# Two-layer-norm hybrid block on eight cores: the MoBA values projected first, and the feed-forward weights loaded earlier

## The chip, the cores and the metric

The kernel runs on 8 cores of one Trainium2 chip, four on each die. Every core does the same program on its own 64 rows of the output and its own window of the input. The metric is the time of one execution on the device, in microseconds (us), taken by the slowest core; lower is better. TensorE multiplies, VectorE (DVE in the profile), ScalarE (ACT) and GpSimd (POOL) do the element-wise work, and SyncE (SP) issues all the loads.

## What is computed

The reference is one decoder block with three token mixers side by side. Sequence 512, width 1024, heads of 64, feed-forward width 2816, all float32.

```python
proj = x @ w_in
fq, fk, fv, ff, mq, mk, mv, lx, lg = split(proj)
y_fox  = fox_attention(fq, fk, fv, cumsum(log_sigmoid(ff + b)))   # 6 heads, causal, decay bias
y_moba = moba_attention(mq, mk, mv)                               # 6 heads, top-3 past blocks + own block
h      = rglru(conv4(lx))                                         # 256 channels, linear recurrence
y      = rmsnorm_per_head(concat(y_fox, y_moba, gelu(lg) * h))
x      = layer_norm(ALPHA * x + y @ w_out)
x      = layer_norm(ALPHA * x + (silu(x @ w_gate) * (x @ w_up)) @ w_down)
```

With 512 positions all past blocks are among the chosen three, so the kernel runs both attentions as causal attention over the whole window.

## The kernel before

Each core holds the 512-position window `x` transposed, and needs keys, values and the recurrence over the whole window, but queries and everything after attention for its own 64 rows only.

All weights are streamed once. They are cut into units of 128 x 1024 (512 KB; a values unit has 780 or 768 columns, about 390 KB). Their order is the list `units`: x in four units (`X`), the recurrence's input projection (`LX`, 2), queries with gate (`QG`, 8), keys per pair of heads (`K`, 6; pairs 0 to 2 are MoBA, 3 to 5 FoX), MoBA values (`VM`, 4), FoX values (`VF`, 4), the output projection (`O`, 8), then gate/up (`GU`, 44) and down (`DN`, 22) of the feed-forward. SyncE issues one transfer per unit in this order, on one queue, and waits before each until its place in memory is free. A table built at the top hands out places: 17 in `raw`, then 5 in `raw_late` (free once the recurrence is done, `lru_done`), 8 in `raw_more` (the memory of `x_hi` and `x_lo`), 7 in `raw_last` (the attention's memory, `pv_done`), 8 in `raw_parts` (the memory of `w_hi` and `w_lo`) and one in `raw_early`. `OPENS` says at which point of the list each of these is opened.

The products before the softmax run in float32r with a split in two: ScalarE copies a unit to its high part (`w_hi`, the helper `high`), VectorE or GpSimd subtracts to make the low part (`w_lo`, the helper `low`), and TensorE makes three products per chunk: hi x hi, hi x lo, lo x hi. There are four slots for such parts. Keys, the recurrence's input and the values are made this way; queries, output projection and feed-forward use plain float32.

TensorE, ScalarE, VectorE and GpSimd each run a list of calls written out by hand; the order of a list is the order on the engine, and semaphores tie the lists together. The attention works on one pair of heads at a time. `score(p)` makes the logits; VectorE adds the mask and takes the maximum (`mask_scores`); ScalarE takes the exponential (`exponentials`); VectorE divides by the sum (`normalise`); TensorE transposes (`transpose_p`) and multiplies by the values (`probs_times_values`). `k_high`/`k_low` split a pair's keys, `square`, `mean_square`, `rms` and `norm` are the head-wise normalisation. In between stand pieces of the next pairs' `keys` on TensorE. The recurrence (`conv`, `gate`, the exponentials into `a_t` and `th`, `Sqrt`, the scan `recur`) and the forget gate (`ffz`, `ff_log`, `suffix_sums`, `turn_sums`) stand among these. After the output projection (`mix`) come a layer norm, with 50 idle transposes on TensorE (`warm_up`), and the feed-forward, whose tiles of 512 hidden columns each take 8 `GU` and 4 `DN` units.

Of the kernel before, what the change touches and what calls it, by code (L numbers as in the profile page):

```python
# [10 lines left out]
P = 128  # L11
S = 512
# [31 lines left out]
def hymba_rows(nc, x_t, x_own, w_lx, w_qg, w_k, w_vm, w_vf, w_o, w_gu, w_dn, par_in_d, gate_d, kmask_d, valid_d, ln_d,  # L44
# [45 lines left out]
    def low_on_pool(u):  # L90
        kind, n = u[:2]
        return kind in ("VM", "VF")
# [118 lines left out]
    B_QG, B_QT = 2, 7  # L211
# [109 lines left out]
    OPENS = {("K", MOBAP + 1): [1], ("O", 0): [2], ("GU", 1): [3, 4]}  # L321
    place, uses = {}, {}
# [3 lines left out]
    for u in units:  # L326
        if u[:2] == ("GU", 0):
            place[u[:2]], uses[u[:2]] = FIRST[-2], (1, None)
            continue
        before = None  # L330
        if not free:
            for home in OPENS.pop(held[0], []):
                free += range(FIRST[home], FIRST[home + 1])
# [6 lines left out]
        held.append(u[:2])  # L340

# [13 lines left out]

    part_place, part_before = [], []
    free_parts, held_parts = list(range(SLOTS)), []
    for w, u in enumerate(split):
        before = None
        if not free_parts:  # L360
            before = held_parts.pop(0)
            free_parts.append(part_place[before])
        part_place.append(free_parts.pop(0))
        part_before.append(before)
        held_parts.append(w)
# [45 lines left out]
    def _(sp):  # L411
        def load(u):
            before = uses[u[:2]][1]
            if u[:2] == ("GU", 0):

                sp.wait_ge(pv_done, MOBAP)
            elif uses[u[:2]][0] == 1 and place[u[:2]] >= FIRST[4]:

                sp.wait_ge(unit_used, number["O", YT - 1] + 1)
            elif uses[u[:2]][0] == 1 and place[u[:2]] >= FIRST[3]:  # L420

                sp.wait_ge(pv_done, PAIRS)
            elif uses[u[:2]][0] == 1 and place[u[:2]] >= FIRST[2]:

                sp.wait_ge(unit_used, number["VF", DC // 2 - 1] + 1)
            elif uses[u[:2]][0] == 1 and place[u[:2]] >= FIRST[1]:

                sp.wait_ge(lru_done, LT)
# [39 lines left out]
    def _(pool):  # L468
# [34 lines left out]
        for i in range(DC // 2):  # L503
            low("VM", i)
# [842 lines left out]
```

## Time and profile before

| what | value |
|---|---|
| median of 3 runs | 220.04 us (219.05 to 220.12) |
| the profiled execution | 219.94 us |
| its slowest core, first to last instruction | 218.2 us (core 3) |
| the other cores | 212.8 to 217.8 us |
| mean granted TensorE clock, core 3 | 0.938 |
| HBM read | 54.57 MB |
| busy share PE / DVE / ACT / POOL | 91% / 37% / 28% / 10% |

The profile shows one execution on its slowest core. PE stands for TensorE's matmuls and PEld for its weight loads; a float32 matmul shows as two rows. PEclk is the granted share of TensorE's full clock. Times in a view are counted from the start of the core's span, which is 1.7 us shorter than the execution's own time.

### The profile page before, as it was taken

What the parts mean: (1) busy time and instruction counts of PE and PEld (TensorE: products, weight loads), DVE (VectorE), ACT (ScalarE), POOL (GpSimd) and SP (SyncE); (2) the same over time, 40 slices, a digit from 0 to 9 for tenths busy, and PEclk for the clock granted to TensorE, in tenths of its full rate; (3) what the DMA queues carried; (4) which work ended last, traced back from release to release, by engine and by line L of the source; (5) the groups of instructions that cost most, each with busy time, mean ns of one, the idle gap of its engine ahead of it and who ended that gap; (6) DMA issues with size and microseconds to landing.
All of it is one profiled execution on the core that took longest, in us unless ns stands there. A gap on an engine that the chain in (4) does not pass through costs nothing.

```text
span 218.2 us, 2792 instructions; the slowest of 8 cores (212.8 to 218.2 us)
## 1 busy us (share of the span) xinstructions
PE 199.3 (91%) x1113; PEld 137.8 (63%) x1113; DVE 79.9 (37%) x163; ACT 61.6 (28%) x109; POOL 21.6 (10%) x29
## 2 busy tenths in 40 slices
PE   6399969999999999999999999999999999988760
PEld 6377417789988787778899549776365554624210
DVE  0486019957953569763100327010101010010125
ACT  2571133949791525336210233000000000000110
POOL 7300008510000003033030000000000000000000
PEclk9879986999999999999999999998889898899996
DMA  6999999999930000189998699999999999999801
GB/s 129 297 314 339 334 330 329 333 294 325 337 116 0 0 0 3 49 192 297 347 324 330 166 303 299 323 334 271 258 390 299 332 360 330 337 330 344 314 29 48
DMA packets 16349, 55.02 MB, mean 252 GB/s; under 512 B 2000, under 2 KB 2256, under 8 KB 16336
## 3 DMA queue, kind: packets, MB, share of 16 engines
q1 hardware_dynamic: 16336, 54.84, 78.5%
q8 instruction: 9, 0.15, 0.3%
q14 instruction: 4, 0.03, 0.0%
HBM read 54.57 MB, written 0.26 MB: 251 GB/s over the span
## 4 chain that ended last, share of the span: by engine, by line
PE 70%; DMA 17%; SPq 5%; DVE 5%; ACT 1%; issue 1%; DVEq 0%
PE psum L1241 18%; PE psum L1059 10%; DMA raw<-in_w_k 9%; DMA raw_more<-in_w_dn 8%; PE psum L1044 5%; PE psum L1046 5%; PE psum L1045 5%; PE psum L995 5%; PE psum L997 5%; PE psum L996 5%; SPq L437 4%; PE psum L1005 3%; PE psum L1114 2%; PE psum L1138 2%; PE psum L1102 1%; PE psum L1250 1%
## 5 line engine op out<-in xcount | busy, mean ns | idle before, releaser
L995 PE MATMUL psum<-x_hi,w_hi 128*128 128x512 f32 x56 | 23.9, 427 | 2.4 <-DVE w_lo L380 2.4
L380 POOL TENSOR_TENSOR w_lo<-raw,w_hi 128x780 fp32r<-128x780 f32 (+1 forms) x8 | 15.7, 1973 | 87.9 <-ACT w_hi L521 87.9
L1241 PE MATMUL psum<-raw,x_t 128*64 128x256 f32 x168 | 22.2, 413 | 1.0 <-DMA raw<-in_w_gu 1.0
L997 PE MATMUL psum<-x_hi,w_lo 128*128 128x512 f32 x56 | 22.8, 407 | 0.0
L996 PE MATMUL psum<-x_lo,w_hi 128*128 128x512 f32 x56 | 22.7, 406 | 0.0
L1044 PE MATMUL psum<-w_hi,x_hi 128*128 128x390 f32 (+1 forms) x64 | 22.5, 352 | 0.0
L1046 PE MATMUL psum<-w_hi,x_lo 128*128 128x390 f32 (+1 forms) x64 | 21.6, 338 | 0.0
L1045 PE MATMUL psum<-w_lo,x_hi 128*128 128x390 f32 (+1 forms) x64 | 21.6, 338 | 0.0
L690 ACT ACTIVATE silu<-psum 128x256 f32<-128x256 f32 (+1 forms) x6 | 2.2, 366 | 66.9 <-PE psum L1250 66.9
L1241 PEld LDWEIGHTS psum<-raw,x_t 128*64 128x64 f32 x168 | 12.9, 147 | 9.3 <-issue 2.0
L521 ACT ACTIVATE w_hi<-raw 128x1024 fp32r<-128x1024 f32 (+2 forms) x16 | 15.1, 947 | 10.8 <-DMA raw<-in_w_k 6.9
L968 DVE COPY gu_rows<-psum 128x512 f32<-128x512 f32 (+1 forms) x6 | 3.9, 648 | 29.5 <-PE psum L1241 29.5
L995 PEld LDWEIGHTS psum<-x_hi,w_hi 128*128 128x128 f32 x56 | 11.0, 196 | 5.8 <-issue 3.5
L976 DVE TENSOR_TENSOR hid<-psum,silu 128x256 f32<-128x256 f32 (+1 forms) x6 | 2.4, 402 | 33.3 <-ACT silu L690 33.3
L380 DVE TENSOR_TENSOR w_lo<-raw,w_hi 128x1024 fp32r<-128x1024 f32 x8 | 9.8, 1223 | 12.0 <-ACT w_hi L521 11.9
L1059 PE MATMUL psum<-raw_more,hid 128*64 128x512 f32 x40 | 10.9, 648 | 1.9 <-DMA raw_more<-in_w_dn 1.7
L997 PEld LDWEIGHTS psum<-x_hi,w_lo 128*128 128x128 f32 x56 | 10.8, 194 | 2.7
L1045 PEld LDWEIGHTS psum<-w_lo,x_hi 128*128 128x128 f32 x64 | 12.1, 188 | 0.6 <-issue 0.5
L1044 PEld LDWEIGHTS psum<-w_hi,x_hi 128*128 128x128 f32 x64 | 12.1, 188 | 0.6 <-issue 0.5
L996 PEld LDWEIGHTS psum<-x_lo,w_hi 128*128 128x128 f32 x56 | 11.0, 197 | 2.1
L1005 PE MATMUL psum<-ident 128*128 128x128 f32 x72 | 10.4, 316 | 1.9 <-POOL ident L483 1.9
L1046 PEld LDWEIGHTS psum<-w_hi,x_lo 128*128 128x128 f32 x64 | 12.1, 188 | 0.0
(170 smaller groups left out, 275.8 us busy)
## 6 DMA issues: line engine op xcount, KB each, us to landing
raw<-in_w_gu SPq DMA_DIRECT2D x21, 512.0 KB, 17.7
raw_more<-in_w_dn SPq DMA_DIRECT2D x10, 512.0 KB, 18.4
raw<-in_w_qg SPq DMA_DIRECT2D x8, 512.0 KB, 15.2
raw<-in_w_o SPq DMA_DIRECT2D x8, 512.0 KB, 18.3
raw_late<-in_w_gu SPq DMA_DIRECT2D x8, 512.0 KB, 14.1
raw<-in_w_k SPq DMA_DIRECT2D x6, 512.0 KB, 15.9
raw_last<-in_w_gu SPq DMA_DIRECT2D x6, 512.0 KB, 18.8
raw<-in_w_dn SPq DMA_DIRECT2D x5, 512.0 KB, 19.3
```

What stands on the lines that cost most here:

```text
L380: engine.tensor_tensor(part(w_lo, w), raw_of(split[w]), f32(part(w_hi, w)), ALU.subtract)\
L437: sp.dma_start(raw_of(u), u[2]).then_inc(raw_in[place[u[:2]]], 16)
L521: nc.scalar.activation(part(w_hi, w), raw_of(split[w]), ACT.Copy).then_inc(w_hi_done, 1)
L995: nc.tensor.matmul(dst, part(w_hi, w)[:, at], x_hi[:, c, :], start=c == 0, stop=False)
L996: nc.tensor.matmul(dst, part(w_hi, w)[:, at], x_lo[:, c, :], start=False, stop=False)
L997: last = nc.tensor.matmul(dst, part(w_lo, w)[:, at], x_hi[:, c, :], start=False, stop=c == DC - 1)
L1005: nc.tensor.transpose(psum[:, B_T, 0:P], ident[:, :], ident[:, :])
L1044: nc.tensor.matmul(dst, x_hi[:, c, rows], part(w_hi, w)[:, at], start=c == 0, stop=False)
L1045: nc.tensor.matmul(dst, x_hi[:, c, rows], part(w_lo, w)[:, at], start=False, stop=False)
L1046: last = nc.tensor.matmul(dst, x_lo[:, c, rows], part(w_hi, w)[:, at], start=False, stop=c == DC - 1)
L1059: last = nc.tensor.matmul(psum[rows_of(h), bank, :], rows, halves[:, h], start=first, stop=last_one)
L1241: last = nc.tensor.matmul(psum[rows_of(h), B_GU + t % 2, side * FB:(side + 1) * FB], x1_t[:, c, :], tile[:, at:at + FB], start=c == 0, sto ...
```

## The change

1. **Order of the units.** `X0 VM0 X1 VM1 X2 LX0 X3 LX1 VM2 VM3 K0 QG0..7 K1..5`, where it was `X0 LX0 X1 X2 X3 LX1 QG0..7 K0 VM0..3 K1..5`. The smaller transfers (gates, masks, `x_res`) move along.
2. **TensorE's list.** First `VM0` and `VM1` (as `first_values`), then `LX0`, `LX1`, `VM2`, `VM3`, with the gates between, then `K0`, the queries, and a regular loop per pair: five chunks of the next keys, transposes, the last three chunks, mean square, score, probabilities times values. The forget gate's sums move ahead of the first score. `VF0` moves behind `score(4)`, with `transpose_p(4)` now behind `VF0`.
3. **The other lists** follow: the low parts of `VM` move from GpSimd to VectorE; the whole recurrence, both scans included, moves ahead of the low part of the queries; GELU moves behind that; `exponentials(4)` and the split of the last keys now stand ahead of `rms(3)`.
4. **Loads.** `raw_more` and `raw_parts` open in four steps of four places, each when one `VF` unit has been used, instead of after all of `VF` and after the output projection. `GU0`, which waited at the head of the feed-forward's loads for the third pair's `pv_done`, moves behind the load that takes `VF2`'s place. The first layer norm's parameters follow it.
5. **Warm-ups.** 38 transposes instead of 22 at the start, and 38 instead of 50 in the layer norm.

```diff
-    units = [("X", 0, x_t[0], D), ("LX", 0, w_lx[0], D)]
-    units += [("X", i, x_t[i], D) for i in range(1, ST)]
-    units += [("LX", t, w_lx[t], D) for t in range(1, LT)]
+    units = []
+    for i in range(2):
+        units += [("X", i, x_t[i], D), ("VM", i, w_vm[i], 2 * VMCOLS)]
+    for t in range(LT):
+        units += [("X", 2 + t, x_t[2 + t], D), ("LX", t, w_lx[t], D)]
+    units += [("VM", i, w_vm[i], 2 * VMCOLS) for i in range(2, DC // 2)]
+    units += [("K", 0, w_k[0], D)]
     units += [("QG", c, w_qg[c], D) for c in range(DC)]
-    units += [("K", 0, w_k[0], D)]
-    units += [("VM", i, w_vm[i], 2 * VMCOLS) for i in range(DC // 2)]
...
-        return kind in ("VM", "VF")
+        return kind == "VF"
...
-    OPENS = {("K", MOBAP + 1): [1], ("O", 0): [2], ("GU", 1): [3, 4]}
...
+    vf_parts = [part_place[split_number["VF", i]] for i in range(DC // 2)]
+    after_vf = []
+    for i in range(DC // 2):
+        after_vf += [FIRST[2] + i, FIRST[2] + DC // 2 + i, FIRST[4] + vf_parts[i], FIRST[4] + SLOTS + vf_parts[i]]
+    OPENS = {("K", PAIRS - 1): list(range(FIRST[1], FIRST[2])),
+             ("O", 0): after_vf + list(range(FIRST[3], FIRST[4]))}
...
+                elif slot >= FIRST[4]:
+
+                    sp.wait_ge(unit_used, number["VF", vf_parts.index((slot - FIRST[4]) % SLOTS)] + 1)
...
+                elif slot >= FIRST[2]:
+
+                    sp.wait_ge(unit_used, number["VF", (slot - FIRST[2]) % (DC // 2)] + 1)
...
+        def first_values(i):
...
+            pe.wait_ge(w_hi_done, w + 1)
+            product(x_hi, w_hi, True, False)
+            pe.wait_ge(x_lo_done, i + 1)
+            product(x_lo, w_hi, False, False)
+            ready("VM", i)
+            product(x_hi, w_lo, False, True).then_inc(unit_used, 1)
...
-        warm_up(22)
-        first_columns()
...
+        warm_up(38)
+        first_values(0)
+        first_values(1)
+        lru_columns(0)
+        lru_columns(1)
+        values("VM", 2, VMCOLS)
...
+        keys(1, range(0, 3))
...
+        last.then_inc(q_turned, 1)
+        suffix_sums()
+        keys(1, range(3, 7))
+        turn_sums()
+        keys(1, range(7, DC))
         score(0)
...
-        warm_up(50)
+        warm_up(38)
```

**TensorE around the fifth score.** In the program before, `score(4)` (L1075 to L1078) is followed by the fourth mean square (L1125) and the last chunks of `keys(5)` (L995 to L997).

```order
L1075 MATMUL psum<-decay,pick 128x512 [waits decay_hi_done,decay_lo_done,masked,k_lo_done]
L1076 MATMUL psum<-k_hi,q_hi 128x512
L1077 MATMUL psum<-k_lo,q_hi 128x512
L1078 MATMUL psum<-k_hi,q_lo 128x512
L1125 MATMUL psum<-norms,headmean 128x128 [waits ms_read,sq_done]
L995 MATMUL psum<-x_hi,w_hi 128x512 [waits w_lo_dve]
```

In the changed program the mean squares of the third pair and of the recurrence (L1144) stand ahead of `score(4)` (L1093 to L1096), and `VF0` (L1062 onwards) right behind it.

```order
L1144 MATMUL psum<-norms,headmean 128x64 [waits ms_read,sq_done]
L1144 MATMUL psum<-norms,headmean 128x128 [waits ms_read,sq_done]
L1093 MATMUL psum<-decay,pick 128x512 [waits decay_hi_done,decay_lo_done,masked,k_lo_done]
L1094 MATMUL psum<-k_hi,q_hi 128x512
L1095 MATMUL psum<-k_lo,q_hi 128x512
L1096 MATMUL psum<-k_hi,q_lo 128x512
L1062 MATMUL psum<-w_hi,x_hi 128x384 [waits w_lo_pool,gelu_done,ms_read]
```

`VF0`'s first matmul waits for `ms_read`, the reading of the fourth mean square by ScalarE. The chunks of keys that stood between are gone.

**ScalarE at the same place.** In the changed program the rows from the square of the recurrence's output (L578) to the second half of `rms(3)` (L585):

```order
L578 ACTIVATE norms<-y 128x128 [waits lru_done]
L530 ACTIVATE w_hi<-raw 128x768 [waits unit_used,raw_in10]
L560 ACTIVATE prob,rsum<-prob,nmax 128x512 [waits masked]
L549 ACTIVATE k_hi<-psum 128x512 [waits scores,unit_used]
L583 ACTIVATE norms<-psum,eps 128x128 [waits ms_mm]
L585 ACTIVATE norms<-norms 128x128 [waits ms_read]
```

Before, the exponential (L590) was followed at once by this `rms(3)` (L613), and the split of the last keys (L559) came later.

```order
L608 ACTIVATE norms<-y 128x128 [waits lru_done]
L590 ACTIVATE prob,rsum<-prob,nmax 128x512 [waits masked]
L613 ACTIVATE norms<-psum,eps 128x128 [waits ms_mm]
L615 ACTIVATE norms<-norms 128x128 [waits ms_read]
L521 ACTIVATE w_hi<-raw 128x768 [waits unit_used,raw_in9]
L597 ACTIVATE pts<-psum 128x512 [waits p_tr]
L559 ACTIVATE k_hi<-psum 128x512 [waits scores,unit_used]
```

**SyncE from the output projection's loads on.** Before, the layer norm's parameters (`in_ln`) and `GU0` (`raw_early`) stood ahead of every other load of the feed-forward.

```order
L437 DMA raw<-in_w_o 128x1024 x8
L442 DMA gb<-in_ln 64x512 x4
L437 DMA raw_early<-in_w_gu 128x1024
L437 DMA raw<-in_w_gu 128x1024 x3
L437 DMA raw_late<-in_w_gu 128x1024 x5
L437 DMA raw<-in_w_gu 128x1024 x6
L437 DMA raw_more<-in_w_gu 128x1024
```

Now thirteen units of `GU` stand between.

```order
L449 DMA raw<-in_w_o 128x1024 x8
L449 DMA raw<-in_w_gu 128x1024 x4
L449 DMA raw_late<-in_w_gu 128x1024 x5
L449 DMA raw<-in_w_gu 128x1024 x4
L449 DMA raw_early<-in_w_gu 128x1024
L454 DMA gb<-in_ln 64x512 x4
L449 DMA raw<-in_w_gu 128x1024
L449 DMA raw_more<-in_w_gu 128x1024
```

## Rows read from the trace of the kernel before

**Rows 1.** Windows of core 3: stretch, length, five engines, clock, DMA share, GB/s.

```profile
0.00:63.44 63.44, 55.67 (x246) 42.93 (x247) 35.10 (x54) 32.97 (x43) 14.25 (x25) 0.93 0.93 299
63.44:89.85 26.41, 25.95 (x133) 20.94 (x132) 18.01 (x45) 10.23 (x24) 1.83 (x1) 1.00 0.00 1
89.85:210.35 120.50, 116.62 (x733) 73.75 (x731) 22.67 (x54) 17.88 (x42) 5.52 (x3) 0.94 0.93 297
```

**Rows 2.** Waits of SyncE's queue, the longest: total, times, longest.

```profile
SPq L442 <- PE psum L1114: 44.5, 1, 44.5
```

**Rows 3.** Chain that ended last, its end: start, length, what.

```profile
192.63 17.73 DMA raw_more<-in_w_dn
210.40 1.10 PE psum L1059 x4
```

**Rows 4.** Windows of core 3, TensorE alone: stretch, length, busy, clock, DMA, GB/s.

```profile
10.11:23.04 12.93, 12.93 (x48) 0.88 0.99 325
23.04:30.69 7.65, 7.65 (x33) 0.94 1.00 332
30.69:33.12 2.43, 0.01 (x2) 0.81 0.99 334
33.12:37.60 4.48, 4.48 (x12) 0.60 0.99 323
53.51:62.04 8.53, 8.53 (x50) 1.00 0.94 323
62.39:68.06 5.67, 5.67 (x27) 1.00 0.02 9
79.00:83.12 4.12, 3.67 (x17) 1.00 0.00 0
131.25:137.71 6.46, 6.11 (x57) 1.00 0.98 308
137.71:191.76 54.05, 54.05 (x384) 0.88 1.00 324
146.00:163.00 17.00, 17.00 (x112) 0.81 1.02 303
163.00:168.00 5.00, 5.00 (x42) 0.99 0.97 297
```

**Rows 5.** Timeline of ScalarE: start, length, operation, shapes, idle before and its releaser.

```profile
6.90 1.06 ACT L529 ACTIVATE x_hi<-raw 128x1024 fp32r<-128x1024 f32 x1 [4.81 <-DMA raw<-in_x_t]
50.40 1.28 ACT L585 ACT_TABLE_LOAD   x1
98.31 0.73 ACT L590 ACTIVATE prob<-prob,nmax 128x512 f32<-128x512 f32 x1 [3.20 <-DVE nmax L801]
99.03 0.35 ACT L613 ACTIVATE norms<-psum,eps 128x128 f32<-128x128 f32 x1
101.63 0.60 ACT L559 ACTIVATE k_hi<-psum 128x512 fp32r<-128x512 f32 x1
```

**Rows 6.** Timeline of VectorE: start, length, operation, shapes.

```profile
50.72 1.23 DVE L840 TENSOR_TENSOR xc<-xc,valid 128x1024 f32<-128x1024 f32 x1
77.64 1.49 DVE L732 SCALAR_TENSOR_TENSOR ffz<-ffz 128x24 f32<-128x24 f32 x7
83.00 1.23 DVE L894 TENSOR_TENSOR_SCAN xb<-a_t,th 128x512 f32<-128x512 f32 x1
84.26 1.73 DVE L896 TENSOR_TENSOR y<-xb,gelu 128x64 f32<-128x64 f32 x1
97.57 0.69 DVE L801 CUSTOM_DVE_ANT_0 prob<-psum,kmask 128x512 f32<-128x512 f32 x1 [1.92 <-issue]
135.04 0.88 DVE L955 SCALAR_TENSOR_TENSOR x_res<-z,rstd,gb 128x256 f32<-128x256 f32 x2
```

**Rows 7.** Timeline of GpSimd: one low part of VF.

```profile
84.07 1.83 POOL L380 TENSOR_TENSOR w_lo<-raw,w_hi 128x768 fp32r<-128x768 f32 x1 [39.76 <-ACT w_hi L521]
```

**Rows 8.** Cores: span and mean granted clock of core 6.

```profile
core 6: 215.9 us, clock 0.992
```

More of the change, by code:

```diff
@@ L365, in hymba_rows, with raw_of, split_low_count, wait_raw @@
         held_parts.append(w)
+    vf_parts = [part_place[split_number["VF", i]] for i in range(DC // 2)]
[4 more added lines that the diff above has]
+             ("O", 0): after_vf + list(range(FIRST[3], FIRST[4]))}
+    place, uses, loads = {}, {}, []
+    free = list(range(RAW))
+    taken = [0] * FIRST[-1]
+    held = []
+    for u in units:
+        if u[:2] == ("GU", 0):
+            place[u[:2]], uses[u[:2]] = FIRST[-2], (1, None)
+            first_gu = u
+            continue
+        before = None
+        if not free:
+            free += OPENS.pop(held[0], [])
+        if not free:
+            before = held.pop(0)
+            free.append(place[before])
+        place[u[:2]] = free.pop(0)
+        taken[place[u[:2]]] += 1
+        uses[u[:2]] = (taken[place[u[:2]]], before)
+        held.append(u[:2])
+        loads.append(u)
+        if before == ("VF", 2):
+            loads.append(first_gu)
+    def raw_of(u):
+        return slot_ap(place[u[:2]])[:, 0:u[3]]
+    def split_low_count(u):
+        w = split_number[u[:2]]
+        return (w_lo_pool if low_on_pool(split[w]) else w_lo_dve), low_count[w]
+    def wait_raw(eng, u):
+        eng.wait_ge(raw_in[place[u[:2]]], 16 * uses[u[:2]][0])
+    def x_unit(buf, i):
+        return buf[:, 2 * i:2 * i + 2, :].rearrange("p c n -> p (c n)")
     def part(buf, w):
@@ L442, in load_norm @@
                     sp.dma_start(gb[rows_of(b), i, :], ln_d[2 * n + i, b].partition_broadcast(ROWS)).then_inc(gb_in, 16)
-        for u in units:
+        for u in loads:
             load(u)
@@ L503, in _ @@
         for i in range(DC // 2):
-            low("VM", i)
-        for i in range(DC // 2):
             low("VF", i)
@@ L575, in gate @@
                 .then_inc(gates_done, 1)
-        gate(0)
-        gate(1)
-        gate(2)
-        gate(3)
-        high("K", 1)
-        act.wait_ge(log_decay_done, 2)
-        act.wait_ge(gates_done, LT)
-        for t in range(LT):
-            nc.scalar.activation(a_t[:, t, :], ri[:, 0, t, :], ACT.Exp, scale=lam[:, 6, t:t + 1]).then_inc(decay_done, 1)
-            nc.scalar.activation(th[:, t, :], ri[:, 0, t, :], ACT.Tanh, scale=lam[:, 7, t:t + 1]).then_inc(decay_done, 1)
         def exponentials(p):
@@ L615, in rms @@
             nc.scalar.activation(norms_of(n, cnt), norms_of(n, cnt), ACT.Exp, scale=-0.5).then_inc(rstd_done, 1)
-        exponentials(0)
+        for i in range(2):
+            x_high(i)
+            high("VM", i)
+        for t in range(LT):
+            x_high(2 + t)
+            high("LX", t)
+        act.wait_ge(par_in, 16)
+        nc.scalar.activation(lam[:, 0, :], par[:, R_LAM:R_LAM + LT], ACT.Abs).then_inc(lam_exp, 1)
+        act.wait_ge(lam_exp, 1)
+        nc.scalar.activation(lam[:, 1, :], lam[:, 0, :], ACT.Exp, scale=-1.0).then_inc(lam_exp, 1)
+        high("VM", 2)
+        high("VM", 3)
+        xb_copy(0)
+        high("K", 0)
+        xb_copy(1)
+        gate(0)
+        gate(1)
+        high("K", 1)
         high("K", 2)
-        act.wait_ge(root_arg, 1)
-        nc.scalar.activation(th[:, :, :], th[:, :, :], ACT.Sqrt).then_inc(root_done, 1)
-        high("K", 3)
-        nc.scalar.preload_act_table_set("natural_log_exp_and_others")
         act.wait_ge(ff_read, 1)
```

368 lines of the change are left out of this document (166 added, 202 removed).

## The prediction

> **What bounds the kernel now.** I read the windows of the load stream first, then SyncE's waits, the end of the chain and TensorE's windows. The stream runs in two parts: until 63.4 us, when the output projection's weights are in and every place is taken, and from 89.9 to 210.4 us. In the 26.4 us between, the DMA share is 0.00 [rows 1]. SyncE stands in one wait of 44.5 us, for a matmul of line 1114, the third pair's probabilities times values [rows 2]. It goes on at 89.85 with the layer norm's parameters and `GU0` [rows 1]. That hole is paid for at the end: the last chain is a load of 17.7 us that lands at 210.4, and 1.1 us of matmul behind it [rows 3]. Before that, TensorE is the bound: in the feed-forward it is busy for all of 54.05 us from 137.71 to 191.76 [rows 4], by which 52 of the 66 units and four turns of tiles are done. So two things set the time: when TensorE gets to the feed-forward, and that it runs into the end of the stream in its last 20 us.
>
> **The loads.** 66 units are left when the stream restarts. After the change, 15 (four `GU` in freed `raw`, five in `raw_late`, four more, `GU0` and one) need no `VF` unit to be used, and go out between 63 and about 101 us as places free. The other 51 begin when `VF0` is used, by the schedule below at about 106, with `VF1` to `VF3` 4.3 to 5 us apart and four places each time; four loads take 6.4 us, so the stream no longer starves. A unit of 524 KB takes 1.6 us at the 332 GB/s of a full stretch [rows 4]; the first lands at 6.9 us, where ScalarE takes it up [rows 5]. 106 + 5 for the restart + 51 x 1.6 + 1.6 for parameters = 194 us. TensorE needs the last unit after 200. So the loads stop being a bound, with some 10 us to spare.
>
> **The feed-forward** then takes TensorE's own time: 54.05 us as now for 52 units and four turns. Less 4 x 0.7 for turns, that is 0.99 per unit, so the last 14 units and two turns (0.7 and 0.35) are 14.9, and all of it 68.9, against 73.8 now (137.71 to 211.5 [rows 3, 4]): **-4.9**.
>
> **The layer norm.** TensorE's 50 idle transposes take 5.5 us of the 6.46 (57 rows in 6.11, 0.11 each [rows 4]), while the two halves of the normed rows are written from 135.04 on in 0.88 [rows 6]: the first is ready at 135.5, 4.3 after the output projection. With 38 (4.2 us) the turn starts at 4.35: **-1.15**.
>
> **The early order.** Now TensorE starts at 10.11; `LX` takes until 23.04, the queries 7.65, and then TensorE stands for 2.43, since `K0` is queued behind eight query units [rows 4]. At 33.1 it has done 19.0 us of work (11.3 + 7.65). After: `VM0` is three quarters of a unit, lands at 8.4, and with 0.85 for its high part TensorE starts at 9.35. Its 38 warm-up transposes end at about 8.3, so it starts at full clock. A `VM` unit costs 4.27 (two in 8.53) and an `LX` unit 5.67 (as a `K` unit does) [rows 4]. Each later unit is in and split before its turn: `LX0` lands at 14.1, `X3` at 16.1, `LX1` at 18, `VM2` at 19. So three `VM` and two `LX`, 24.1 us of work, are done at 33.4: ahead by 24.1 - 19.0 - 0.3, **-4.8**. The stand of 2.43 is followed by a stretch at a granted clock of 0.60, in which 12 matmuls take 4.48 instead of 2.8 [rows 4]: **-1.7**. And 15 matmuls around 80 us take 4.12 instead of 3.5 [rows 4], a wait for a pair's low keys that the regular loop covers: **-0.6**.
>
> **The new waits.** I lay the lists out with the durations of these rows: 1.23 for a 1024-wide operation of VectorE and 1.23 for one scan, 0.69 for a mask [rows 6], 1.28 for a table load, 0.6 for a split of keys, 0.73 for an exponential [rows 5].
> - *Forget gate.* The last gate's sigmoid ends at 44.9 (it waits behind `K2`'s landing at 40.3 and the copies of the values). ScalarE then needs 5.1 (a high part, two small ones, a table load, four exponentials), to 50.0. VectorE: three 1024-wide operations (3.2), `k_low(0)` 0.6, then 19 small dependent ones at 0.21 each (seven in 1.49 [rows 6]), 4.0: `ff_log` at 57.8. TensorE, from 33.4 on, has two pairs of gates (1.7 each, two float32 matmuls at the 0.9 of a query unit), `VM3` 4.3, `K0` 5.7, the queries 7.65, three chunks 2.1 and the turn of the queries 0.35 behind it at 56.9 to 57.1: **+0.7**.
> - *Low part of the queries.* Behind `ff_log` VectorE has th x xc 1.2, two scans 2.4, `K4`'s low part 1.2 and q_lo 1.1: 63.6. TensorE is there at 62.0: **+1.6**.
> - *First pair.* GELU 0.3, a table load 1.3 [rows 5], the decay's two halves 1.4, mask, exponential and division 2.1: probabilities at 68.7; TensorE, after five chunks of keys, at 67.85: **+0.9**.
> - *The two mean squares* ahead of `score(4)` are tied by ScalarE: Ln 0.35 [rows 5], then an Exp and the next square, which read as much or less, 0.3 each, and hand-offs: **+1.1**.
> - *`VF0`* waits for `ms_read`, and the order on ScalarE puts `exponentials(4)` and the last split of keys ahead of it. Score to mask 0.3, mask 0.7, exponential 0.75, split 0.6, Ln 0.35 [rows 5, 6]: **+2.65**. Before, the last chunks of `keys(5)` lay over this. Behind it stand `transpose_p(4)` and all of `VF`, and with `VF` the loads.
> - Half clock after that: a stand of 2.43 brought it once [rows 4], this one is as long: **+1.7**. The shorter ones I leave free of it.
>
> Elsewhere the loop holds: from a score to its probabilities are 3.0 us, under five chunks of keys of 3.5.
>
> VectorE can be held by GpSimd: a multiplication of 64 columns took 1.73 us, from 84.26 to 85.99, under a low part that GpSimd had from 84.07 to 85.9 [rows 6, 7]. `VF3`'s low part will run while the mask of `score(4)` wants to start. If that mask is held too, `VF0` is 1.0 later; no row shows an operation that reads PSUM held, so I take 0 and keep 1.0 for the range. The Trainium skill, "SBUF — State Buffer" (SBUF: two separate sides), says that only VectorE operations in a two-port mode or with two SBUF inputs lose to GpSimd; the mask reads one operand from SBUF, so by it the sum gets nothing, and by the other reading +1.0.
>
> **Sum.** The output projection ends at 131.25 - 4.8 - 1.7 - 0.6 + 0.7 + 1.6 + 0.9 + 1.1 + 2.65 + 1.7 = 132.8, 1.55 later than now. +1.55 - 1.15 - 4.9 = -4.5. The profiled execution took 219.94, which is at the median of the runs (220.04): **215.4 us**. So the early lead is spent on waits; the gain is that of the loads.
>
> **Rivals.**
> - *The waits are not there.* The three on VectorE's chain (3.2) rest on sums of some thirty operations, and half clock on one example (core 6 shows a mean of 0.992 and so never had it [rows 8]). Without both: 215.4 - 3.2 - 1.7 = 210.5. For it: ends that I place within 1 to 2 us. Against it: `VF0`'s wait follows from the order alone. Chance 0.2.
> - *Slower: the clock stays at 0.81 through the feed-forward.* Now core 3 gets 0.81 for 17 us, then 0.99 for 5 with TensorE as busy as before, 0.88 in the mean over the 54 us [rows 4]. If the feed-forward, now without waits for loads, stays at 0.8125 from start to end, it is 68.9 x 0.88 / 0.8125 = 74.6: +5.7, so 221.1. It decides below a mean of about 0.825. The Trainium skill, "TensorE: Matmul & The Clock Gate" (Seeing it yourself), says that a peak-current limiter takes a whole die to 13/16 of the clock when its cores multiply densely, and holds it while the load lasts. The trace agrees on the level and not on the hold: the clock came back with TensorE busy, and core 6 was hardly touched [rows 8]. Chance 0.1.
> - *Slower: the loop does not hold.* If the low part of the keys or the probabilities come late by 1.5 us in each of four pairs, for instance behind GpSimd's low parts, the output projection ends 6 us later: 221.4. Against it: 0.5 us is to spare by the rows. Chance 0.1.
> - *The loads still end last.* The stream would have to run at 1.9 us per unit or restart 13 us later; then the feed-forward's 4.9 is gone: 220.3. Chance 0.05.
>
> **Numbers.** The forecast has 0.55. Its own range is 212.8 to 218.2 (landings by 1 us, the mask's 1.0, half clock once more or not at all). The range that holds 8 in 10: 210.5 to 220.8. A measurement of this kernel can tell about 0.5% (1.1 us) from no change: faster than 218.9 has 0.55 x 0.95, 0.2 and a little of the slower cases, 0.74; within, 0.12; slower than 221.1, 0.14.
>
> **What would show it.** Right: no stretch with a DMA share near 0 between 63 and 90 for longer than some us, last load landed near 194, TensorE's wait for ScalarE (`ms_read`) of about 2.6 us ahead of `VF0`, waits for VectorE near 57 and 62, output projection ended near 132.8, a feed-forward of 69. Wrong: if the chain's end is again a load, if TensorE waits inside the pairs' loop, or if the granted clock of the feed-forward is below 0.825 on the slowest core.

## The result, and the profile after

| | before | after |
|---|---|---|
| median | 220.08 us (219.05 to 221.81, 4 runs) | 209.47 us (208.94 to 219.96, 4 runs) |
| profiled execution | 219.94 us | 209.88 us |
| slowest core | 218.2 us, clock 0.938 | 208.2 us (core 1), clock 0.971 |

The ratio is 0.951, 95% interval 0.9455 to 0.9565: 4.9% faster, where 2.1% was forecast, and below the range's lower end of 210.5. The execution of 219.96, in which the four cores of one die stand at a clock of 0.91 to 0.92 and take 217.4 to 218.2 us, is left out of the ratio; what it means comes up below.

The cores of the profiled execution of after, span and mean granted clock; all eight are alike:

```profile
core 0: 205.0 us, clock 0.987
core 1: 208.2 us, clock 0.971
core 5: 207.5 us, clock 0.980
core 6: 207.3 us, clock 0.985
```

TensorE of core 1, after: stretch, length, busy (instructions), granted clock, DMA share, GB/s. They answer to [rows 4].

```profile
8.63:17.38 8.75, 8.75 (x48) 1.00 0.99 311
17.38:28.65 11.27, 11.27 (x49) 1.00 1.00 330
46.32:53.34 7.02, 7.02 (x33) 1.00 0.95 300
55.85:58.95 3.10, 0.66 (x4) 1.00 0.96 312
58.95:64.96 6.01, 6.00 (x23) 0.72 1.00 314
96.32:97.96 1.64, 0.75 (x6) 1.00 1.05 277
97.96:101.82 3.86, 1.39 (x5) 0.85 0.36 79
101.82:108.67 6.85, 6.85 (x24) 0.59 0.15 58
134.75:140.09 5.34, 5.17 (x44) 1.00 1.02 344
140.09:201.39 61.30, 61.30 (x462) 1.00 0.89 296
```

The last row is the result. The whole feed-forward takes 61.30 us at a clock of 1.00, where 68.9 were forecast and 73.76 were taken before. It is the same on all eight cores (61.30 to 61.31). The rows above it are the stage ahead: it ends (134.75, the output projection's end) 3.5 us later than before, with a wait at 55.85 to 58.95, one at 97.96 to 101.82, and half clock behind each.

The longest waits of TensorE, core 1, after: total, times, longest.

```profile
PE psum L1062 <- ACT norms L583: 2.5, 1, 2.5
PE psum L1103 <- DVE ffz L873: 2.4, 1, 2.4
PE psum L1144 <- ACT norms L578: 0.9, 1, 0.9
PE psum L1121 <- DVE prob L785: 0.5, 1, 0.5
```

L1062 is `VF0` behind `ms_read`, L1103 `suffix_sums` behind `ff_log`, L1144 the mean squares, L1121 the first pair's transposes. Core 1 had half clock behind the wait at L1103. Six of the eight cores had none there, and they show a fourth wait between these, at L1094, the first score. On core 3:

```profile
PE psum L1103 <- DVE ffz L873: 1.6, 1, 1.6
PE psum L1094 <- issue: 1.0, 1, 1.0
PE psum L1121 <- DVE prob L785: 0.8, 1, 0.8
```

```profile
61.75 1.14 DVE L888 SCALAR_TENSOR_TENSOR q_lo<-psum,q_hi 64x384 fp32r<-64x384 f32 x2
```

The view names no releaser for L1094 ("issue"). The first score starts at 62.98 there, right behind the end of the queries' low part at 62.89, for which it waits in the program.

The loads, all engines, answering to [rows 1], and the end of the chain, answering to [rows 3]:

```profile
0.00:53.80 53.80, 51.04 (x248) 40.29 (x249) 30.50 (x51) 28.04 (x36) 6.76 (x21) 1.00 0.95 299
53.80:108.87 55.07, 48.59 (x223) 39.71 (x222) 25.11 (x67) 21.92 (x45) 7.36 (x4) 0.91 0.62 205
108.87:196.58 87.71, 87.54 (x630) 56.95 (x630) 15.10 (x38) 9.22 (x24) 0.00 (x0) 1.00 0.95 312
```

```profile
197.81 3.61 PE psum L1077 x16
201.44 0.70 DVE z L936
```

```profile
196.00:199.00 3.00, 3.00 (x16) 1.00 0.00 0
```

The loads end by 196.0 us, as the last row (TensorE alone) shows, and the chain ends in 16 matmuls instead of a load of 17.7 us. SyncE's wait of 44.5 us [rows 2] is gone. Of the hole of 26.4 us two short ones are left: in the page's slices of 5.2 us, those from 88.5 and from 104.1 us show 6 and 3 GB/s.

### The profile page after: what moved, and what is told of

Its sections match the earlier page's. It is cut to its first block, busy times and chain, and to the rows that moved or that the text cites. A ratio compares the mean times of both kernels' runs of the same rounds, so it can differ in the third digit from the quotient of the medians.

```text
span 208.2 us, 2817 instructions; the slowest of 8 cores (205.0 to 208.2 us)
## 1 busy us (share of the span) xinstructions
PE 192.0 (92%) x1117; PEld 138.2 (66%) x1117; DVE 75.1 (36%) x167; ACT 61.2 (29%) x109; POOL 14.1 (7%) x25
## 4 chain that ended last, share of the span: by engine, by line
PE 61%; DMA 15%; DVE 10%; ACT 6%; issue 3%; SPq 3%; DVEq 0%; ACTq 0%
PE psum L1258 19%; PE psum L1077 13%; DMA raw<-in_w_k 8%; DMA raw<-in_w_lx 6%; PE psum L1062 3%; PE psum L1063 3%; PE psum L1003 3%; PE psum L1001 3%; PE psum L1002 3%; PE psum L1064 3%; SPq L449 3%; PE psum L1133 3%; PE psum L1011 2%; PE psum L1267 2%; ACT w_hi L530 1%
## 5 line engine op out<-in xcount | busy, mean ns | idle before, releaser
L1001 PE MATMUL psum<-x_hi,w_hi 128*128 128x512 f32 x64 | 27.1, 423 | 0.0
L1002 PE MATMUL psum<-x_lo,w_hi 128*128 128x512 f32 x64 | 26.1, 408 | 0.0
L1003 PE MATMUL psum<-x_hi,w_lo 128*128 128x512 f32 x64 | 25.9, 404 | 0.0
L1062 PE MATMUL psum<-w_hi,x_hi 128*128 128x384 f32 (+1 forms) x48 | 18.0, 374 | 2.5 <-ACT norms L583 2.5
L390 DVE TENSOR_TENSOR w_lo<-raw,w_hi 128x1024 fp32r<-128x1024 f32 (+1 forms) x12 | 13.6, 1137 | 10.1 <-ACT w_hi L530 9.9
L1063 PE MATMUL psum<-w_lo,x_hi 128*128 128x384 f32 (+1 forms) x48 | 17.3, 360 | 0.0
L1064 PE MATMUL psum<-w_hi,x_lo 128*128 128x384 f32 (+1 forms) x48 | 17.2, 358 | 0.0
L778 DVE CUSTOM_DVE_ANT_0 prob<-psum,kmask 128x512 f32<-128x512 f32 x6 | 4.2, 692 | 25.4 <-PE psum L1096 25.4
L390 POOL TENSOR_TENSOR w_lo<-raw,w_hi 128x768 fp32r<-128x768 f32 x4 | 7.4, 1840 | 84.2 <-ACT w_hi L530 84.2
L1062 PEld LDWEIGHTS psum<-w_hi,x_hi 128*128 128x128 f32 x48 | 9.9, 206 | 3.2 <-ACT norms L583 2.9
L1011 PEld LDWEIGHTS psum<-ident 128*128 128x128 f32 x76 | 9.8, 158 | 2.8 <-POOL ident L495 1.9
## 6 DMA issues: line engine op xcount, KB each, us to landing
raw<-in_w_gu SPq DMA_DIRECT2D x21, 512.0 KB, 17.7
```

Source lines behind the costliest of these rows:

```text
L390: engine.tensor_tensor(part(w_lo, w), raw_of(split[w]), f32(part(w_hi, w)), ALU.subtract)\
L1001: nc.tensor.matmul(dst, part(w_hi, w)[:, at], x_hi[:, c, :], start=c == 0, stop=False)
L1002: nc.tensor.matmul(dst, part(w_hi, w)[:, at], x_lo[:, c, :], start=False, stop=False)
L1003: last = nc.tensor.matmul(dst, part(w_lo, w)[:, at], x_hi[:, c, :], start=False, stop=c == DC - 1)
L1011: nc.tensor.transpose(psum[:, B_T, 0:P], ident[:, :], ident[:, :])
L1062: nc.tensor.matmul(dst, x_hi[:, c, rows], part(w_hi, w)[:, at], start=c == 0, stop=False)
```

## The experiments

What decides here differs from core to core, so each result is given in two numbers: the median span of the cores that kept a mean clock of at least 0.96 over the execution ("full clock"), and of those with 0.90 to 0.94, whose feed-forward ran at 0.81 wherever a profile shows it. The few cores between 0.94 and 0.96 or below 0.90 are left out. The experiments fell on four chips; before was run on each. The time of an execution is its longest span and 1.7 to 2 us more, so it lies some 3 us above the median at full clock. Spans, us:

| kernel | full clock | feed-forward at 0.81 | before, same chip |
|---|---|---|---|
| after | 206.4 | 217.9 | |
| before_again | 214.9 | 217.0 | 215.4 / 216.8 |
| before_new_loads | 211.2 | 216.7 | 215.4 / 216.8 |
| after_old_loads | 217.2 | 218.0 | 215.4 / 216.8 |
| after_rms_first | 201.5 | 212.9 | 215.4 / 216.8 |
| after_again | 207.2 | 219.3 | 216.5 / 218.4 |
| after_quarter_loads | 207.7 | 219.4 | 216.5 / 218.4 |
| after_warm50 | 208.8 | 220.6 | 216.5 / 218.4 |
| after_queries_first | 199.6 | 211.2 | 216.5 / 218.4 |
| queries_first_warm22 | 199.4 | 212.1 | 216.7 / 218.3 |
| after_filled_wait | 205.4 | 217.9 | 216.7 / 218.3 |
| before_loads_warm38 | 213.2 | 217.6 (4 cores) | 216.7 / 218.3 |
| after_gu0_first | 213.7 | 219.6 | 216.7 / 218.3 |
| after_third | 207.4 | 219.4 | 215.4 / 217.5 |
| queries_only | 204.1 | 215.9 | 215.4 / 217.5 |
| queries_first_same_chip | 199.2 | 211.5 | 215.4 / 217.5 |

### The clock: before_again, after_again, after_third, after_quarter_loads

The first three are the kernels before and after, unchanged. "Pair" in this part means a pair of cores (0-1, 2-3, 4-5, 6-7): the cores at 0.81 come in such pairs.

> The kernel before, unchanged, for the granted clocks of more executions. Theory P (the 0.8125 of the feed-forward belongs to the kernel before): every execution shows means of about 0.93 to 0.97 on most cores, as the profiled one did, and 219 to 221 us. Theory A (it is an accident of single executions, and the profiled one of before had it): some executions show 0.97 to 0.99 on all eight cores; their time is then set by the loads alone and is still 217 to 219 us, since core 6 took 215.9 us at a clock of 0.992.

> The changed kernel, unchanged, for more executions and their clocks. On cores that keep a clock of about 0.98 the span is 205 to 208 us, as in its profile. On cores whose feed-forward is at 0.8125 throughout, it takes 72.6 us (as measured in the runs before this one) instead of 61.3, and the span is 217 to 219 us. Theory S (what decides is the state of the slowest pair of cores): executions with one such pair take 219 to 220.5 us, no less than the kernel before, and those without one 208.9 to 210. Theory R (the gain of 4.9% holds on every chip and in every execution): all but a few take 209 to 211 us.

> The changed kernel once more, for its cores' spans on the same chip as the two versions beside it. Cores at full clock in the feed-forward: 205 to 209 us, a wait of 2.4 to 2.5 us for ff_log and one of 2.5 for ms_read on TensorE, half clock near 60 on some cores and near 101 on all.

before_again took 220.25 us (ratio 1.0017, 0.9985 to 1.005). In its profile every core's feed-forward is at 0.81 from 7 to 9 us after its start until past its end. Core 1, TensorE:

```profile
137.70:210.20 72.50, 72.50 (x462) 0.83 0.93 308
```

Of all cores of before on that chip 42 of 200 kept the full clock, and they needed 215.4 us against 216.8: the loads bind either way. On the three other chips seven executions of before had no core at 0.81, and they took 219.6 to 221.3 us. after_again gave 210.53 to 210.88 us where no core had 0.81, and 220.6 to 222.1 in the three of six executions where one pair or more had (ratio of the first kind 0.956, 0.9498 to 0.9621); after_third 210.33, and 221.2 to 224.9 in five of six. So theory S holds, its times being 1 us low, and theory R fell: the 4.9% are the gain of an execution in which no pair of cores falls to 0.81. With one such pair the changed kernel takes what before takes, and its cores at 0.81 are 1 to 2 us behind those of before. That is the more common case: 9 of the 16 executions of the changed kernel had such a pair. Theory A holds against P, though not on the first of these chips, where each execution of before had some pair at 0.81: the kernel before has cores and executions of both kinds, and takes 219 to 223 us with either, not the 217 to 219 of theory A. One more of its executions took 234.74 us, with a pair at a mean of 0.82.

after_quarter_loads, in the helper `load`:

```diff
-            sp.dma_start(raw_of(u), u[2]).then_inc(...)
+            few = slice(6 * P if u[0] in ("GU", "DN") and uses[u[:2]][0] > 1 else 0, u[3])
+            sp.dma_start(raw_of(u)[:, few], u[2][:, few]).then_inc(...)
```

> The changed kernel in which every unit of the feed-forward that goes into a place already used once (37 of 66) loads only its last 256 of 1024 columns; the rest of the place keeps older data, so this leaves out part of the computation's input, and its time is read for the loads and the clock only. TensorE does the same matmuls. Theory T (the 0.8125 needs nothing but TensorE's own work): the feed-forward keeps it, on as many cores as in the changed kernel, also where the DMA share is low, and takes 72.6 us there. Theory D (it needs the loads beside it): it is gone or ends when the loads end. At full clock the feed-forward stays at 61.3 us, since no load bounds it.

Cores 4 and 6 of its profile, TensorE in the feed-forward, and core 4 where the clock falls and for 35 us in which nothing is loaded:

```profile
139.20:212.60 73.40, 73.35 (x462) 0.82 0.32 98
139.20:146.00 6.80, 6.75 (x60) 0.93 0.99 332
170.00:205.00 35.00, 35.00 (x216) 0.81 0.00 1
```

```profile
140.90:202.20 61.30, 61.28 (x462) 1.00 0.40 119
```

30 of its 88 cores had 0.81 in the feed-forward or a lower mean (after_again, same chip: 10 of 48), and it stays at a DMA share of 0.00. So theory D fell: the loads do not hold it. Whether they help to bring it stays open, since the clock falls here 4.5 us into the feed-forward, while the first uses of the places still load in full (a share of 0.99), as in the changed kernel. At full clock the feed-forward is 61.3 us with full or cut loads, so in the changed kernel no load bounds it.

### The loads: after_old_loads, before_new_loads, before_loads_warm38, after_gu0_first

```diff
+# after_old_loads: the changed kernel with
-             ("O", 0): after_vf + list(range(FIRST[3], FIRST[4]))}
+             ("O", 0): list(range(FIRST[2], FIRST[3])),
+             ("GU", 1): list(range(FIRST[3], FIRST[5]))}
+# raw_more waits for VF3, raw_parts for O7; GU0 in its place in the list, behind pv_done
```

> The changed kernel with the load plan of before (raw_more opened after all of VF, raw_last and raw_parts after the output projection, GU0 at the head of the feed-forward's loads behind the third pair's pv_done). Theory L (the new load plan carries most of the gain): the stream restarts at about 94 us, a load ends last again, and the time is 216 to 221 us. Theory C (the gain came from a clock that was 1.0 instead of 0.88 in the feed-forward, whatever the loads): 209 to 211 us. If the clock of 0.8125 is tied to the old load plan, it is back in the feed-forward here.

Seven of eleven executions took 220.3 to 222.5 us; ratio to before 1.0065 (1.0032 to 1.0099), a little slower than before. The other four had a pair below a mean of 0.87 and took 228.7 to 233.9 us (the median of all is 222.49). 39 of its 88 cores kept the full clock, and their span is 217.2. The end of core 1's chain, whose clock is 0.976:

```profile
193.88 16.53 DMA raw_more<-in_w_dn
210.46 1.10 PE psum L1076 x4
```

So the new order of the work, with both warm-ups, gains nothing without the load plan: on the cores at full clock a load ends last again, as in [rows 3]. Theory L.

before_new_loads is the reverse, the plan of after (the tables and waits of its diff) in the kernel before; before_loads_warm38 adds the warm-ups.

```diff
+# before_new_loads; before_loads_warm38 has also:
-        warm_up(22)
+        warm_up(38)
-        warm_up(50)
+        warm_up(38)
```

> The kernel before with the new load plan alone (raw_more and raw_parts opened in four steps behind the VF units, GU0 behind VF2's place, the norm's parameters behind it); order of the units and of all other engines as before. Theory L: the stream no longer ends last, and the feed-forward takes TensorE's own time: with the clock at 0.88 as in the profile of before 68.9 instead of 73.8, 215.0 us; with the clock at 1.0, 61.5 us, 207.7 us. Theory C (the loads were no bound): 219 to 220 us at 0.88. The granted clock of the feed-forward says whether 0.8125 goes with the order of the work ahead of it (then it is here as in before) or with the load plan (then it is gone).

> The kernel before with the new load plan and both warm-ups of the changed one (38 at the start, 38 in the layer norm). Theory: the layer norm gives 1.12 us (measured as 6.46 against 5.34) and the start 1.7 to 3.4, if its half clock goes: cores at full clock in the feed-forward take 207 to 208.5 us instead of 211.2, those at 0.8125 take 212.5 to 214 instead of 216.7. Then little of the gain is left for the order itself, since the changed kernel has 206.8 and 218.5. Rival: the wait of 2.43 us for the queries' loads swallows the start's part, and only 1.1 us come.

before_new_loads: 219.93 us, ratio 0.9995 (0.996 to 1.003); all its executions had pairs at 0.81. Its ten cores at full clock took 211.2, 4.2 less than before's. before_loads_warm38: ratio 0.9892 (0.9787 to 0.9997, too wide to call), cores at full clock 213.2 against 216.7, and the four at 0.81 took 217.6, not 212.5 to 214. So the warm-ups, 1.1 us and more by the forecast, show no gain on top of the loads. The forecasts near 207 at full clock fell as well: on seven of eight cores in the profile of the latter the chain still ends in a load, which lands between 200.4 and 208.5 us, as on core 2:

```profile
190.46 18.04 DMA raw_more<-in_w_dn
```

What stands in the way is one wait. SyncE of core 1 of before_loads_warm38:

```profile
SPq L446 <- DVE y L903: 29.9, 1, 29.9
```

That is `lru_done`, for `raw_late`. In the old order the recurrence ends only at 94; three units of the feed-forward are sent by 64 us and the fourth at 94.4. In the changed order the recurrence ends near 65, and eleven are sent by 76. So loads and order need each other: on cores at full clock the plan gives 3.5 to 4.2 us without the new order, the new order costs 1.8 without the plan, both together give 8 to 9.3. Where the feed-forward is at 0.81 none of the three gives anything.

```diff
+# after_gu0_first: the changed kernel with
-            first_gu = u
+            loads.append(u)
             continue
-        if before == ("VF", 2):
-            loads.append(first_gu)
```

> The changed kernel with GU0 and the norm's parameters at the head of the feed-forward's loads again, waiting there for the third pair's pv_done (at about 94 us); the opening in four steps stays. 13 units that went out between 63 and 94 then queue behind that wait: 94 + 5 for the restart + 65 x 1.6 = 203 us for the last load, against 199.5 at which TensorE takes the last units. Theory: the end comes 4 to 6 us later on a core at full clock, 211 to 213 us, and 0 to 1 later where the feed-forward is at 0.8125. Rival (the steps carry the load part alone): within 1 us of the changed kernel.

Cores at full clock: 213.7 against 207.2 and 207.4 for the changed kernel (on other chips), 6 to 6.5 us later, a little more than the theory said; at 0.81 nothing is lost. On its four cores at full clock the chain ends in a load again. The one wait in SyncE's queue, core 5:

```profile
SPq L447 <- PE psum L1131: 36.5, 1, 36.5
```

Of the 8 to 9 us, 6 hang on where `GU0` and the norm's parameters stand in the list.

### The waits: after_rms_first, after_filled_wait, queries_only, after_queries_first, queries_first_same_chip

```diff
+# after_rms_first, ScalarE
         high("VF", 3)
+        rms(3)
         exponentials(4)
         k_high(5)
-        rms(3)
```

> The changed kernel with rms(3) ahead of exponentials(4) and k_high(5) on ScalarE. Theory: the wait of 2.6 us ahead of VF0 goes, and with it the stretch at half clock behind it, in which VF0 took 6.85 instead of 4.2 us: 2.6 + 2.6, 204.3 us. Rival 1: the half clock comes anyway, or only the wait goes: 206.9 us. Rival 2: the wait moves to transpose_p(4), since its probabilities come no earlier: 208 to 209.5 us.

```diff
+# after_filled_wait, TensorE
         score(4)
+        for _ in range(22):
+            nc.tensor.transpose(psum[:, B_PROJ, 0:P], ident[:, :], ident[:, :])
         values("VF", 0, VCOLS)
```

> The changed kernel with 22 idle transposes on TensorE between score(4) and VF0, where it waits 2.6 us for ms_read. Nothing that VF0 waits for comes sooner. Theory W (wait and clock are two costs): VF0 starts where it did, at 100.7 to 103.3, but at full clock, and takes 4.2 instead of 6.85 us; a core at full clock in the feed-forward takes 204.3 us instead of 207. Theory O (all 5.3 us that rms(3) first gave are the wait and what hangs on it): no gain, or 0.2 us lost.

TensorE of core 3 of after_rms_first, the 2.3 us up to `VF0` and then `VF0`; and the same of core 5 of after_filled_wait, from 4.9 us ahead of it:

```profile
95.00:97.28 2.28, 1.65 (x7) 1.00 0.43 120
97.28:101.50 4.22, 4.22 (x26) 1.00 0.37 128
```

```profile
97.00:101.89 4.89, 4.21 (x28) 1.00 0.45 125
101.89:106.10 4.21, 4.21 (x24) 1.00 0.29 117
```

With `rms(3)` first the wait is gone and `VF0` takes 4.22 us. With idle transposes in the wait, `VF0` starts no sooner (101.2 to 102.1; 100.7 to 103.3 in after_again) and takes 4.21. In the profile of after it took 5.8 to 7.1 us (6.85 on core 1), as half clock lasts 6.8 us on five cores and 3.4 on three. So wait and clock are two costs, theory W: 2.5, and 1.6 to 2.9. In spans, after_rms_first brings 4.5 to 5.9 us (201.5 against 207.2 and 207.4, on chips where before is 1.1 slower and equal), and the filled wait 2 (205.4). The 204.3 expected of the latter took the longer half clock for all cores. No execution of after_rms_first had all cores at full clock, so no measured time stands beside the 204.3 us expected of it. In the other kernels with the new order such an execution is 2.8 to 3.7 us above the median span, which makes 204.3 to 205.2, an estimate. With pairs at 0.81 it took 214.9 to 216.3 us, and 225.2 and 225.5 in two of seven executions with a pair at 0.86.

queries_only and after_queries_first (the latter with `rms(3)` first too; run twice):

```diff
         ins.then_inc(ff_log, 1)
-        dve.wait_ge(root_done, 1)
-        step(nc.vector.tensor_tensor(th[:, :, :], th[:, :, :], xc[:, :, :], ALU.mult))
-        settled()
-        recur(0)
-        recur(1)
-        low("K", 4)
         dve.wait_ge(q_hi_done, 2)
...
+        dve.wait_ge(root_done, 1)
+        step(nc.vector.tensor_tensor(th[:, :, :], th[:, :, :], xc[:, :, :], ALU.mult))
...
+        recur(0)
+        recur(1)
         dve.wait_ge(kmask_in, 16)
...
         k_low(1)
+        for t in range(LT):
+            nc.vector.tensor_tensor(y[:, t, :], xb[:, t, S - ROWS:S], gelu[:, t, :], ALU.mult).then_inc(lru_done, 1)
+        low("K", 4)
         low("K", 5)
...
-        suffix_sums()
         keys(1, range(3, 7))
-        turn_sums()
+        suffix_sums()
         keys(1, range(7, DC))
+        turn_sums()
         score(0)
```

ScalarE takes GELU, and the table load behind it, ahead of the copy of the sums.

> The changed kernel with the queries' low part directly behind ff_log, GELU ahead of the sums' copy, and suffix_sums and turn_sums later on TensorE, but with rms(3) left behind exponentials(4) and k_high(5). Theory (the two groups of waits are separate and add up): the waits for ff_log and for the first pair's probabilities go and with them the half clock near 60, the wait ahead of VF0 (2.5 us) and the half clock near 101 stay; full-clock cores take 3 to 4 us less than the changed kernel on this chip. Rival (ff_log's wait only covers the later one for q_lo and the decay, as the sum of the prediction would have it if all three were in a row): 1.5 us or less.

> On top of rms(3) first: the low part of the queries directly behind ff_log on VectorE, ahead of the recurrence's product and scans; the low part of K4 and the product with GELU behind the first pair; on ScalarE GELU ahead of the copy of the sums; on TensorE suffix_sums behind keys(1, 3..7) and turn_sums behind keys(1, 7). Theory: the three waits between the turn of the queries and the first transposes (0.9, 1.0 and 0.8 us on core 1 with rms(3) first) go, 2.9 in all counting the first to the last, and with them the stretch at half clock near 60 where a core had one: the feed-forward starts at about 130.3 us instead of 133; a core at full clock takes 198 us, one with its feed-forward at 0.8125 takes 210. Rival: VectorE is late by as much elsewhere (K4's low part, lru_done), and the start stays at 132.5 to 133.

> The version with both orders changed (rms(3) first, the queries' low part first). If the groups add up: 5 us less than queries_only, 8 to 9 less than the changed kernel, on cores at full clock; 199 to 200 us. Where the feed-forward is at 0.8125, the same difference, 210.5 to 212.

after_queries_first took 199.6 on cores at full clock and 211.2 at 0.81, where 198 and 210 were expected; its feed-forward starts at 130.3 to 132.7. On one chip: changed kernel 207.4, queries_only 204.1, both 199.2. The first group is worth 3.3 us, `rms(3)` 4.9, and they add up to 8.2 of the 8 to 9 expected. What is left of TensorE's waits in queries_only, core 1:

```profile
PE psum L1061 <- ACT norms L583: 2.5, 1, 2.5
PE psum L1108 <- ACT ff_sums L635: 1.3, 1, 1.3
```

The waits for `ff_log`, for the queries' low part and for the probabilities are gone, and with them the half clock near 60 us on all eight cores. One for the sums' copy (L1108) is new, 0.2 to 1.3 us. queries_only took 206.9 us where no core had 0.81 (ratio 0.9356, 0.9319 to 0.9393). The version with both takes 201.83 and 202.28 there (ratio **0.9138**, 0.9101 to 0.9175), 8.6% less than before, and with pairs at 0.81 it takes 212.8 to 213.7: as after_rms_first and queries_only, it is ahead of before there too. In three of eleven executions a pair fell further, to a mean clock of 0.86, and those took 221 to 223.4 us, no less than before. So the median of all six executions on this chip is 217.25 against 221.21, a good deal less than the ratio says.

### The warm-ups: queries_first_warm22, after_warm50

Each is one number: 22 for 38 at the start of after_queries_first, 50 for 38 in the layer norm of the changed kernel.

```diff
-        warm_up(38)
+        warm_up(22)
         first_values(0)
```

> The version with rms(3) and the queries' low part first, with 22 idle transposes at the start instead of 38. Theory (the longer warm-up is why the changed kernel starts at full clock): a stretch at half clock of 3.4 us or more comes back near 9 us on most cores, as in the kernel before, VM0 and VM1 take 1.7 to 3.4 us longer, and a core at full clock in the feed-forward takes 201.3 to 203 us instead of 199.6. Rival: the early lead is swallowed by a later wait for a load or for ff_log, and the feed-forward starts within 0.5 us of where it did (130.3 to 132.7).

> The changed kernel with 50 instead of 38 idle transposes in the layer norm. Theory: from the end of the output projection to the feed-forward's first matmul 6.5 us instead of 5.3, 1.15 more, and the time 1.15 more in the same state of the clock. Rival: the normed rows come later than I read, and the difference is 0.5 or less.

The rival holds at the start: 199.4 against 199.6 us in the span, on two chips that differ by 0.2 in before. Half clock near 10 us is back on four of eight cores, as on core 2 in its first two units of values, against core 3 with none:

```profile
9.18:19.41 10.23, 10.23 (x49) 0.83 0.98 302
```

```profile
7.56:17.06 9.50, 8.85 (x49) 1.00 0.99 300
```

But `VF0` starts at 94.5 to 96.7 us, where it did with 38 (94.7 to 97.1); the lost time is taken up on the way. In the layer norm 50 transposes take 6.46 us on every core and 38 take 5.34: 1.12 us (forecast 1.15), and 1.2 to 1.6 in the spans. Theory.

## Why the prediction was wrong, point by point

- **The feed-forward: the step that failed.** It took the time per unit from 54 us at a mean clock of 0.88 and carried it over as TensorE's own time, 68.9. That mean is made of stretches at 0.81 and at 1.0 [rows 4]. In every profile after it, a feed-forward without load waits takes 61.3 us at 1.00 or 72.4 to 73.4 at 0.81, and never 68.9. Scaled to full clock the same rows give 68.9 x 0.88 = 60.6. I had weighed the lower clock as a rival and not the full one, though core 6 stood at a mean of 0.992 [rows 8] and its feed-forward, TensorE alone, at 1.00:

```profile
137.32:208.95 71.63, 64.66 (x462) 1.00 0.97 318
```

  That rival would have read 215.4 - 8.3 = 207.1. Measured: -7.6 against the sum. The queries' projection has the same flaw on a small scale: 7.65 us at a mean of 0.94 were carried over, and 7.02 came at 1.00.
- **The rival of 0.81 throughout** (221.1, chance 0.1) is what 9 of 16 executions of the changed kernel show: 219.96 to 224.86 us. Its feed-forward takes 73.4 there and not the 74.6 of the prediction, as the clock falls only 4 to 9 us after its start. A chance of 0.1 was too small. The Trainium skill, "TensorE: Matmul & The Clock Gate" (Seeing it yourself), has a die at 13/16 some 5 to 20 us after its third core starts dense matmuls, for as long as the load lasts. The profiles have the fall 4 to 9 us into the feed-forward, though TensorE is over 90% busy for 120 us before that. They agree on the hold in before_again and after it, and not in before, where the clock came back at about 164 us with TensorE busy. They disagree on the trigger: eight cores multiply at 1.00 for all 61.3 us in the profile of after, and it is often two cores of a die that fall and not four.
- **The loads: right.** The loads end by 196.0 (forecast 194), restart at 108.9 (106), and the bound is gone. That fifteen units go out before `VF0` is used was right (the last at 100.15). before_loads_warm38 shows that this rests on the early recurrence, which the prediction did not price by itself.
- **The layer norm: right.** -1.12 against -1.15.
- **The early order: right in its size.** `VM2` ends at 32.93 (33.4), with a start at 8.63 (9.35). The reason given for it in part, a full clock through 38 warm-up transposes, is worth nothing at the end where it was tried (queries_first_warm22).
- **Forget gate, low part of the queries, first pair: shares off, sum about right.** On the six cores without half clock there the three waits are 1.4 to 1.8, 1.0 and 0.8 us, 3.2 to 3.7 in all; forecast were 0.7, 1.6 and 0.9, 3.2 in all. On core 1 they are 2.4, 0 and 0.5: the half clock behind the first slows TensorE by 1.6 us, and the low part is ready in that time. On core 1 `ff_log` came at 58.8 (57.8), and TensorE stood there from 56.5 on (57.1).
- **Mean squares 1.36** (1.64 less 0.28; 1.1), **`VF0`'s wait 2.5** (2.65): right.
- **Half clock: too small.** 2.65 in `VF0` (1.7), and 1.6 more near 60 on core 1, where 12 matmuls of keys took 4.44 us and not 2.8; the prediction left that wait free of it. It came there on two of eight cores in this profile, on six in after_again and on five in after_third. These 2.55 us are why the stage ends at 134.75 and not 132.8 on core 1; the other terms together are 0.6 less than forecast.
- **The mask: right at 0.** See the last section.
- **The loop holds: right.** No wait from the second pair to the mean squares.

Against the forecast: +2.0 ahead of the feed-forward, -7.6 in it, 215.4 + 2.0 - 7.6 = 209.8, and 209.88 was profiled.

## What to carry to other kernels

Read a stage's time together with its granted clock: a time taken at a mean of two levels belongs to neither, so forecast one time per level and give each a chance. A kernel bound by its loads hides the clock, and removing that bound exposes it: the gain is then 5% in one execution and nothing in the next. When one engine's list is reordered, look whether something short that another engine waits for (here one logarithm) has come to stand behind something long that does not need it.

## What the runs showed of the hardware

- **0.81 and the kind of matmul.** In the profiles here 0.81 begins only in stretches of plain float32 products (the queries' projection before, and the feed-forward). The float32r stretches between, on core 1 of after from 8.63 on with TensorE as busy, show 1.00 or half clock. Whether the type is the cause wasn't tried. And the profiles do not hold all states: in three executions without one a pair had a mean clock of 0.81 to 0.82 over the whole kernel (after_old_loads 233.94 us, queries_first_warm22 230.71, before 234.74), which 0.81 in the feed-forward alone cannot make, as that gives 0.90 to 0.94.
- **The new order meets the deeper fall more often.** A pair below a mean of 0.90 stands in 14 of 82 executions of the kernels with the new order, and in 1 of 74 of those with the old one. No run shows why.
- **Half clock follows a wait, not always.** The waits for `ff_log` of 1.4 to 2.4 us were followed by it on two of eight cores in the profile of after, the ones with 2.4 and with 1.8, while three others with 1.8 had none behind theirs. In after_filled_wait seven of eight cores had it behind this wait, and core 0, with 2.4, did not. The wait of 2.5 ahead of `VF0` was followed by it on all eight in after. 22 idle transposes in that wait kept it away on all eight.
- **GpSimd holds VectorE only in some operations.** VectorE and GpSimd of core 1, after:

```profile
83.04 0.95 DVE L785 TENSOR_SCALAR prob<-prob,rinv 128x512 f32<-128x512 f32 x1
99.48 0.69 DVE L778 CUSTOM_DVE_ANT_0 prob<-psum,kmask 128x512 f32<-128x512 f32 x1 [6.54 <-PE psum L1096]
101.26 0.49 DVE L785 TENSOR_SCALAR prob<-prob,rinv 128x512 f32<-128x512 f32 x1
```

```profile
81.85 1.85 POOL L390 TENSOR_TENSOR w_lo<-raw,w_hi 128x768 fp32r<-128x768 f32 x1 [6.38 <-ACT w_hi L530]
98.30 1.82 POOL L390 TENSOR_TENSOR w_lo<-raw,w_hi 128x768 fp32r<-128x768 f32 x1 [6.77 <-ACT w_hi L530]
```

The mask at 99.48 lies under GpSimd's low part for 0.64 us and takes its usual 0.69. The division at 83.04, SBUF to SBUF, takes 0.95 instead of 0.49 and ends 0.29 after GpSimd, which ends at 83.70. It is so on all eight cores: the division in this place takes 0.94 or 0.95, and no mask more than 0.69, even where a low part runs under nearly all of it (the one at 89.69 on core 1, GpSimd from 89.70 on). The Trainium skill, "SBUF — State Buffer" (SBUF: two separate sides), says that only VectorE operations in a two-port mode or with two SBUF inputs lose to GpSimd. The trace agrees for the mask, which reads one operand from SBUF and one from PSUM, and for the multiplication with two SBUF inputs that was held before [rows 6, 7]; the division fits if it runs in a two-port mode, which no row names.
